# A decoder trunk in fp32: two groups of TensorE work moved ahead of a weight unit each

## The diff under test

In both layers the gating product (with its wait for `vn_done`) comes ahead of unit 15 and no longer behind it. The transposes of the first half of `merged` come ahead of both halves of unit 31 and no longer between them; the wait for `gate_sum` 5 stood ahead of unit 31 before, and still does. No instruction is added or taken away.

```diff
                     pe.wait_ge(*L(pT_out, 1))
                     pv(vc, 0, 7)
-                    in_unit(15, 9)
                     pe.wait_ge(*L(vn_done, 1))
                     for g in range(NG):
                         ins = mm(ps[:, 6, P * g:P * g + P], wsT[:, g, :], vn[:, :, HD * g:HD * g + HD],
                                  start=(g == 0), stop=True, skip_group_check=True)
                     ins.then_inc(sgu_mm, 1)
+                    in_unit(15, 9)
                     in_half(32, 9)
                     pe.wait_ge(*L(zexp, 2))
                     p_transposes(zc, 1, 4)
...
-                    in_half(62, 21)
                     m_transposes(0)
-                    in_half(63, 21)
+                    in_unit(31, 21)
                     pe.wait_ge(*L(xT_lo, 7))
```

## The computation

```python
def chunked_sgu(u, v, ln_g, ln_b, w_s, b_s):
    u = jax.nn.gelu(u); v = jax.nn.gelu(v)
    mu = jnp.mean(v, axis=-1, keepdims=True)
    var = jnp.mean(jnp.square(v - mu), axis=-1, keepdims=True)
    vn = (v - mu) * lax.rsqrt(var + EPS) * ln_g + ln_b
    vn = vn.reshape(B, nc, CHUNK, N_GROUPS_B, GROUP_DIM_B)
    mixed = jnp.einsum('gts,bcsgd->bctgd', w_s * tril, vn) + b_s.T[:, :, None]
    return u * mixed.reshape(B, S, W)

def token_mixers(h, ...):
    proj = h @ w_in                      # 1024 x 7076
    y_a = dsa_attention(...)             # top-64 selected softmax attention
    y_b = chunked_sgu(ub, vb, ...)
    y_c = stick_breaking_attention(qc, kc, vc)
    y_d = short_gated_conv(bd, cd, xd, conv_w)
    merged = sum over n of sigmoid(gate_logits[n]) * (y[n] @ w_branch[n])
    return merged @ w_out

# each layer: x = x + token_mixers(rmsnorm(x)); x = x + moe(rmsnorm(x)), 32 experts
```

## Where the time went without the edit

| | |
|---|---|
| median of 3 | 890.07 us |
| profiled execution, its own time | 890.05 us |
| its span | 888.2 us |
| granted TensorE clock, mean | 0.973 |
| PE busy | 823.4 us (93%) |
| DVE busy | 530.0 us (60%) |
| ACT busy | 386.4 us (44%) |
| POOL busy | 117.3 us (13%) |
| chain that ended last | PE 61%, DMA 20%, issue 5%, SPq 5%, DVE 4%, ACT 3%, POOL 1% |

### Profiler output for the unedited kernel

The page is one execution under the profiler, slowest core; times in us unless marked ns, Lnnn a source line. Parts: engine busy times, 40 slices in busy tenths (PEclk is TensorE's granted clock), DMA queues, the critical chain, the costliest instruction groups (busy, mean ns, idle before and its releaser), DMA issues.

```text
span 888.2 us, 20365 instructions
## 1 busy us (share of the span) xinstructions
PE 823.4 (93%) x8763; PEld 658.6 (74%) x8763; DVE 530.0 (60%) x1067; ACT 386.4 (44%) x669; POOL 117.3 (13%) x169
## 2 busy tenths in 40 slices
PE   7999999999999998977899999999999999977874
PEld 7898878887886775654589987888789877654653
DVE  5768698667545555433376778976566455534433
ACT  5546868545412222111275668774454222211113
POOL 2840101212000000000066001022200000000000
PEclk9999999999999999898999999999999999988897
DMA  9966545498969999999997463555986999999994
GB/s 305 389 221 164 170 147 186 143 389 322 395 275 418 420 418 419 421 419 421 401 371 280 151 216 112 183 175 222 407 314 275 421 419 420 418 419 420 420 419 169
DMA packets 63837, 281.47 MB, mean 317 GB/s; under 512 B 5088, under 2 KB 7216, under 8 KB 39168
## 3 DMA queue, kind: packets, MB, share of 16 engines
q1 hardware_dynamic: 62464, 278.45, 80.0%
q0 software_dynamic: 800, 1.40, 1.2%
q10 hardware_dynamic: 480, 0.28, 0.1%
HBM read 279.06 MB, written 1.05 MB: 315 GB/s over the span
## 4 chain that ended last, share of the span: by engine, by line
PE 61%; DMA 20%; issue 5%; SPq 5%; DVE 4%; ACT 3%; POOL 1%; DVEq 0%; ACTq 0%; POOLq 0%
DMA ring<-in_w_exp_up 13%; PE ps L486 12%; PE ps L488 11%; PE ps L487 11%; PE ps L819 8%; PE ps L806 5%; PE ps L833 4%; DMA late<-in_w_exp_up 3%; DMA ring<-in_w_exp_down 3%; SPq L382 3%; PE ps L914 2%; SPq L390 2%; DMA ring<-in_w_in 2%; POOL wide L1546 1%; PE ps L825 1%
## 5 line engine op out<-in xcount | busy, mean ns | idle before, releaser
L1659 DVE TENSOR_TENSOR split_lo<-ring,split_hi 128x1024 fp32r<-128x1024 f32 (+1 forms) x142 | 196.3, 1419 | 41.2 <-ACT split_hi L1132 40.0
L486 PE MATMUL ps<-split_hi,hT_hi 128*128 128x512 f32 (+2 forms) x416 | 161.3, 388 | 3.4 <-DVE hT_lo L1669 1.4
L1132 ACT ACTIVATE split_hi<-ring 128x1024 fp32r<-128x1024 f32 (+1 forms) x144 | 145.5, 1049 | 29.4 <-PE ps L488 27.2
L487 PE MATMUL ps<-split_lo,hT_hi 128*128 128x512 f32 (+2 forms) x416 | 157.6, 379 | 0.0
L488 PE MATMUL ps<-split_hi,hT_lo 128*128 128x512 f32 (+2 forms) x384 | 145.3, 378 | 0.0
L2071 DVE TENSOR_TENSOR wsT<-mb,ps 32x64 f32<-32x64 f32 x256 | 54.9, 215 | 140.6 <-ACT mb L1342 138.0
L1342 ACT ACTIVATE mb<-ps 128x64 f32<-128x64 f32 x64 | 14.3, 223 | 243.1 <-PE ps L819 243.1
L486 PEld LDWEIGHTS ps<-split_hi,hT_hi 128*128 128x128 f32 x416 | 78.2, 188 | 22.1 <-issue 3.7
L487 PEld LDWEIGHTS ps<-split_lo,hT_hi 128*128 128x128 f32 x416 | 78.3, 188 | 12.9
L488 PEld LDWEIGHTS ps<-split_hi,hT_lo 128*128 128x128 f32 x384 | 72.2, 188 | 13.2
L1563 POOL TENSOR_TENSOR idx<-idx,wt 128x128 f32<-128x128 f32 x32 | 12.1, 399 | 392.0 <-PE ps L839 308.5
(11 more groups left out here) (278 smaller groups left out, 1314.3 us busy)
## 6 DMA issues: line engine op xcount, KB each, us to landing
ring<-in_w_in SPq DMA_DIRECT2D x52, 1024.0 KB, 9.9
ring<-in_w_exp_gate SPq DMA_DIRECT2D x45, 1024.0 KB, 24.8
ring<-in_w_exp_up SPq DMA_DIRECT2D x45, 1024.0 KB, 26.1
late<-in_w_exp_down SPq DMA_DIRECT2D x39, 1024.0 KB, 26.7
ring<-in_w_exp_down SPq DMA_DIRECT2D x16, 1024.0 KB, 26.7
new_pair<-in_w_exp_gate SPq DMA_DIRECT2D x10, 1024.0 KB, 18.9
new_pair<-in_w_exp_up SPq DMA_DIRECT2D x10, 1024.0 KB, 21.0
late<-in_w_exp_gate SPq DMA_DIRECT2D x9, 1024.0 KB, 24.1
```

The lines of the kernel that those rows point to most:

```text
L486: mm(dst, st[0], mv[0], start=start, stop=False, skip_group_check=True)
L487: mm(dst, st[0], mv[1], start=False, stop=False, skip_group_check=True)
L1132: A(half_view(split_hi[:, v % SPLITS, :], v), raw_half(v, l), ACT.Copy).then_inc(hi_done, 1)
L1659: V.tensor_tensor(half_view(split_lo[:, v % SPLITS, :], v), raw_half(v, l), half_view(split_hi[:, v % SPLITS, :], v).bitcast(F32), ALU.sub ...
```

## Timing with the edit

Slower: a run takes 0.57% more time than it did.

The changed kernel takes 896.1 us, median of 11 runs (892.63 to 897.65), against 890.1 us of the kernel before, 11 runs. The ratio is 1.0057, with a 95% interval of 1.004 to 1.0075: slower, by more than was forecast. The profiled execution took 894.49 us; its span is 892.8 us, 4.6 us longer than before, at a mean granted clock of 0.972.

What follows compares the result with a forecast made beforehand. TensorE was taken to set the mixer's pace, waiting at times for a chain through the other engines. Two layers of 1.35 us lost less 0.24 us saved gave 2.2 us more, so 892.3 us, range 891.2 to 893.3 us.

Steps and rivals of the forecast that it cites:

- The new wait: Mixer, gating product ahead of unit 15: TensorE gets there before GpSimd's last instruction and stands still about 2.75 us in each layer.
- The old wait that pays for part of it: Before the stick-breaking transposes: TensorE's 1.40 us idle time for ScalarE's exponential is filled by the delay.
- "1.35 us are left, in each layer": Around unit 15 in the mixer: net loss per layer, 2.75 - 1.40 = 1.35 us.
- The second move: Transposes of `merged` ahead of unit 31: earlier splits of unit 32 save the 0.24 us gap ahead of the output projection.
- "no more": Behind unit 31: saving stops at 0.24 us, as later transposes still wait for the last gate, which needs all of it.
- That the expert stage passes the delay on: Behind the mixer: expert loads wait for buffers the mixer frees, so a later mixer shifts them too; 2.2 us in total.
- The rival: Experts, bound by transfers issued far ahead, absorb the delay and the mixer's tail shortens: 889.9 us; within 0.2% had 0.24.
- The sum: Whole kernel, both layers: 2 x (1.35 - 0.24) = 2.2 us slower, so 892.3 us.

## Review

### Why the prediction missed: the wait was seen, its clock was not

**The main cause.** Moving the gating product ahead of unit 15 makes TensorE wait 2.56 us in each layer for an operand that GpSimd finishes at about 105.7 us in layer 0, and after this wait the granted clock falls to 0.50 (1.2 GHz) for a little over 3 us. In the stretch from the attention product ahead of unit 15 to the transposes of the stick-breaking weights that costs 14.35 - 11.59 = 2.76 us. With small matmuls in the wait the clock stayed at 1.00 and the same stretch took 12.74 us: 1.15 us are the wait, 1.61 us the clock. In time, the kernel took 895.77 us with only the gating product moved, 891.37 us with both groups moved and the wait filled with small matmuls, 889.46 us with the gating product between the two halves of unit 15, where there is no wait, and 889.67 us before.

**The new wait: right.** The forecast was 2.75 us in each layer, from the time at which the next matmul could start to the end of GpSimd's last instruction; the trace shows 2.56 us of idle time, counted from the end of the last matmul.

**The old wait that pays for part of it: right.** The 1.40 us wait for ScalarE's exponential ahead of the stick-breaking transposes is gone after the change. The forecast of 1.35 us left over stands against 1.15 us measured with the clock held up. It took the new wait from start to start and the old one as idle time; both as idle time give 2.56 - 1.40 = 1.16 us.

**"1.35 us are left, in each layer": the term that failed.** This term of the sum, the new wait less the old one, took TensorE to go on after the wait at the pace it had before it. It did not: matmuls of unit 15 started 0.43 us apart, not 0.23. The term should have been 2.76 us, twice the forecast: the clock was put at nothing, without a reason, and it cost 1.61 us. The trace of before had a wait of 1.40 us with the clock at 1.00 throughout, which was no evidence for one of 2.56 us. The evidence stood elsewhere in that trace: behind its start TensorE waits over 2 us for transfers eleven times, all in the expert stages, and with nine of these waits the clock goes to 0.50. One of them, with the stretch behind it:
```profile
417.92 3.20 PE L819 MATMUL ps<-new_pair,yy 128*32 128x128 f32 x64 [2.59 <-DMA new_pair<-in_w_exp_up]
```
```profile
418.00:419.00 1.00, 1.00 (x22) 0.92 (x25) 0.00 (x0) 0.00 (x0) 0.00 (x0) 0.50 1.00 418
```
The Trainium skill, "TensorE: Matmul & The Clock Gate", Part 1, says that the array runs at 1.2 GHz by default, that activity releases it to 2.4 GHz, and that the clock events of three measured kernels show these two levels only. The trace agrees: single microseconds have 0.50 or 1.00, apart from those in which the clock changes. By that rule a new wait is a reason to ask for the clock behind it.

**The second move (the transposes of `merged` ahead of unit 31), 0.24 us a layer: right in size.** The gap ahead of the output projection went, the stretch from the wait ahead of unit 31 to the second transposes shrank from 12.47 to 12.24 us, and with these transposes moved alone the kernel took 889.19 us, ratio 0.9996 (0.9985 to 1.0006). The reason given for "no more", that the later transposes wait for the last gate, does not show as a wait: TensorE is busy without a gap up to them, so there was nothing more to win in this stretch.

**That the expert stage passes the delay on: right.** In the changed kernel's profile the gathering of the tokens starts 2.2 us late in layer 0 (248.43 us, not 246.21), the next layer's first transposes 2.0 us late (446.12, not 444.14), and the span ends 4.6 us late. The rival, that transfers issued far ahead absorb it and the kernel ends at 889.9 us, fell.

**The sum.** With the measured terms it is 2 x (2.76 - 0.23) = 5.1 us, of which 0.22 us a layer come back between the stick-breaking transposes and unit 31 (90.91 us, before 91.13): 4.6 us. That the profiled span grew by just this is luck: a fall of the clock in the router of layer 1 added some 0.5 us, and the two expert stages gave back as much (the delay went from 2.2 to 2.0 us in the first, from 4.85 to 4.6 us in the second). The forecast was 2.2 us, and its range ended at 893.3 us.

**What stays open.** The medians differ by 6.0 us, the ratio of 1.0057 is worth 5.1 us; both are more than 4.6 us, and the difference has no cause shown. Single runs of the changed kernel took 897.0 to 897.7 us at a mean granted clock of 0.960 to 0.963, and 892.6 to 895.1 us at 0.968 to 0.972. In the profiled execution with only the gating product moved the clock also fell in the router, in both layers (0.66 in five microseconds of layer 0, at 1.00 before), for about 0.5 us each. The changed kernel has one such fall, in layer 1. It does not need the new wait: with only the transposes of `merged` moved, it stands in layer 0 as well (0.66 in five microseconds) and costs the same 0.5 us. Whether the change makes such falls more frequent was not tried. Nor is it known how much the falls in the expert stages add: of the waits over 2 us in them nine of eleven brought a fall in the trace of before, and ten of ten in that of the changed kernel.

### What to carry to other kernels

Before a small job is moved ahead of a large one, compare the time at which its operand is ready with the time at which TensorE would get there; here the same job ahead of unit 15 cost 6.1 us of kernel time, and half a unit later nothing. When a change adds a wait on TensorE, price the matmuls behind it at the lower clock too, in this kernel 1.6 us on top of a wait of 2.56 us. If the wait can't be avoided, small matmuls that fit inside it were a cheap cure for the clock part here, and for that part only: the kernel still took 891.37 us against 889.67 us.

### What the runs showed of the hardware that was not expected

A single wait of 2.56 us, between stretches in which TensorE was fully busy, brought 1.2 GHz for a little over 3 us, in both layers of both traces that have it. The waits of 1.40 us ahead of the stick-breaking transposes in the kernel before did not. The six traces of this case, counted behind their first microseconds, bear this out: TensorE waits 64 times for over 2 us, the shortest 2.06 us, and 61 times the clock goes to 0.50 in the wait or behind it; the three exceptions waited 2.24, 2.84 and 2.89 us. Of the 21 waits of 1.07 to 1.71 us none is followed by a fall. A wait is not the only thing that comes before one: in the router the clock went to 0.50 while TensorE was busy without a gap. The fall need not coincide with the wait: in layer 0 of the changed kernel it came as the wait ended (gating product 1.97 us), with only the gating product moved some 1.5 us later, when the gating product had run at the full clock (1.16 us) and unit 15 took the loss. Both stretches took the same 14.35 and 14.36 us. With ten small matmuls (2.45 us) in the wait, and a gap of 0.28 us left, the clock stayed at 1.00.
